# Strassen's seven products for 18 of the 22 units of an MLP's up projection

## The chip, the cores and the metric

One core of a Trainium2 chip runs the whole kernel. Every weight matrix comes from the chip's memory by DMA. The metric is the device time in microseconds (us) of one execution, as the median of several runs.

## The reference, cut to what matters

A decoder trunk of two layers over 512 tokens of 1024 features: a mixer of three kinds of attention, cross-attention, and a gated MLP with a causal convolution of width 3. The change touches the MLP's first half only, the up projection to 2 x 2816 columns, the convolution and the gate:

```python
def conv_ffn(h, w_up, conv_w, conv_b, w_down):
    u = h @ w_up
    a, b = u[..., :D_FF], u[..., D_FF:]
    a = lax.conv_general_dilated(a, conv_w[:, None, :].astype(a.dtype), window_strides=(1,),
                                 padding=[(CONV_WIDTH - 1, 0)], dimension_numbers=('NWC', 'WIO', 'NWC'),
                                 feature_group_count=D_FF) + conv_b
    return (jax.nn.gelu(a) * b) @ w_down
```

## The kernel before

Each float32 matrix product is made of three products in the type fp32r: an operand x is split into a high half (x rounded by a copy to fp32r) and a low half (x minus the high half), and `three` runs low x high, high x low and high x high into the same bank. The low half of a weight is made by GpSimd (POOL) with one subtraction (`low_half`, L795), the high half by ScalarE (ACT, `cast_halves`, L937).

Weights stream in units of 1 MB, 70 for each layer. A unit lands in one of two places of `raw` (its DMA is issued by SP at L746, once the unit before last has its low halves), is split into `w_hi` and `w_lo`, and is used by TensorE (PE). The up projection is units 36 to 57 (`U_UP` 36, `U_DOWN` 58): an even unit gives two columns of 128 features of a (values for the convolution), the odd unit behind it the two columns of b (the gate) at the same place. In `cols_gemm` the 128 x 128 weight block stands in the array and all 512 tokens of the normalised, transposed activations move through it (`a_hi`, `a_lo`), 8 blocks of the 1024 inputs for each column: 48 matmuls of 512 columns for a unit, into two PSUM banks. Only the first pair, units 36 and 37, runs in two halves of 256 tokens (`up_hi`, `up_lo`), since it starts while the second half of the activations is still being made.

VectorE (DVE) applies the three taps of the convolution to each column f straight out of its bank (L1687 to L1689, one tensor_scalar and two scalar_tensor_tensor into `conv`), ACT the gelu into `gel` (L1244), and DVE multiplies gate and gel into `gT` (L1676). The down projection, units 58 to 69, reads gT, split by ACT (`g_parts`) and DVE (`g_rest`, L1670). Three of those splits are made within the loop over up columns.

Each engine works through its own queue in the written order. Semaphores hold an instruction until another engine's work is done, and what is queued behind it on its engine waits too. The chunk of code that lays down a queue is one block for each engine (sync, gpsimd, scalar, vector, tensor); the order of the loops in the block is the order on the engine.

## Time and profile before

| | us |
|---|---|
| median of 3 runs | 1682.44 (1682.21 to 1682.44) |
| span of the profiled execution, first to last instruction | 1680.4 |
| PE busy in it | 1666.1 |
| POOL busy | 841.7 |
| ACT busy | 725.6 |
| DVE busy | 655.7 |

A profile is one execution, taken by the hardware profiler; its own time outside the span is not shown, and the median of the runs is 2.0 us above the span. Busy time of an engine is the sum of its instructions; matmuls overlap, and so PE's rate is better read from the starts of its matmuls. A row of the timeline gives the start, the length, the engine, the line, the operation, what it wrote from what, and how many equal instructions it merges. "Idle before" with a name says how long the engine did nothing before that and what released it. PEld is the load of weights into the array, which lies beside PE's matmuls.

### The profile page before, as it was taken

Reading aid. Unit: us, or ns where it says so; the run is one execution under the profiler, and the core shown is the slowest. Engines: PE = TensorE matmul, PEld = TensorE weight load, DVE = VectorE, ACT = ScalarE, POOL = GpSimd, SP = SyncE. Lnnn points to the kernel's source line nnn. Section 1 sums busy time; section 2 is a strip of 40 time slices with the busy share of each in tenths; the row PEclk is TensorE's granted clock in tenths of the full one; section 3 lists DMA queues with packets and bytes.
Section 4 is the critical chain, followed back from the end, with each engine's and each line's share of the span. In section 5 each row is a group of like instructions: output and inputs, shape, how many; then the busy total and the mean of one; then the engine's idle time right before and its main releaser. Section 6 shows DMA issues by size and latency. Waiting matters only on the chain.

```text
span 1680.4 us, 23253 instructions
## 1 busy us (share of the span) xinstructions
PE 1666.1 (99%) x9217; PEld 1366.6 (81%) x9217; DVE 655.7 (39%) x1423; ACT 725.6 (43%) x1386; POOL 841.7 (50%) x553
## 2 busy tenths in 40 slices
PE   9999999999999999999999999999999999999998
PEld 7888776888898888888888887768888988888886
DVE  3454665163272222311233456652442622232113
ACT  6326777363361222232362367764543522222322
POOL 4447667463443444445623567665634344443552
PEclk9999999999999999999999999999999999999999
DMA  6234111242232223232323340122413223332322
GB/s 227 76 96 137 51 27 52 80 146 75 64 99 96 85 95 100 76 125 100 110 93 100 93 139 27 26 53 87 163 50 109 81 75 101 100 101 75 106 95 75
DMA packets 101191, 154.15 MB, mean 92 GB/s; under 512 B 4396, under 2 KB 76380, under 8 KB 101084
## 3 DMA queue, kind: packets, MB, share of 16 engines
q1 hardware_dynamic: 98572, 147.16, 26.9%
q10 hardware_dynamic: 2512, 5.51, 0.9%
q8 instruction: 74, 1.21, 0.3%
q14 instruction: 33, 0.27, 0.1%
HBM read 150.56 MB, written 2.10 MB: 91 GB/s over the span
## 4 chain that ended last, share of the span: by engine, by line
PE 95%; ACT 1%; issue 1%; DVE 1%; POOL 1%; DVEq 0%; ACTq 0%; POOLq 0%
PE banks L1730 27%; PE banks L1732 27%; PE banks L1731 27%; PE banks L2045 4%; PE banks L2098 4%; PE banks L2074 4%; PE banks L1858 1%; PE banks L1774 1%; DVE proj L1559 1%; PE banks L2094 0%; PE banks L2242 0%; PE banks L1762 0%; POOL w_lo L795 0%; ACT w_hi L937 0%; ACT rows L906 0%
## 5 line engine op out<-in xcount | busy, mean ns | idle before, releaser
L795 POOL TENSOR_TENSOR w_lo<-raw,w_hi 128x1024 fp32r<-128x1024 f32 (+2 forms) x262 | 629.1, 2421 | 656.2 <-ACT w_hi L937 643.5
L937 ACT ACTIVATE w_hi<-raw 128x1024 fp32r<-128x1024 f32 (+2 forms) x264 | 259.8, 1028 | 643.4 <-PE banks L1732 635.5
L1730 PE MATMUL banks<-w_hi,a_lo 128*128 128x512 f32 (+1 forms) x864 | 332.5, 385 | 0.1
L1732 PE MATMUL banks<-w_hi,a_hi 128*128 128x512 f32 (+1 forms) x864 | 330.1, 382 | 0.0
L1731 PE MATMUL banks<-w_lo,a_hi 128*128 128x512 f32 (+1 forms) x864 | 330.0, 382 | 0.0
L1730 PE MATMUL banks<-a_hi,w_lo 128*128 128x512 f32 x768 | 299.6, 390 | 0.0
L1732 PE MATMUL banks<-a_hi,w_hi 128*128 128x512 f32 x768 | 298.9, 389 | 0.0
L1731 PE MATMUL banks<-a_lo,w_hi 128*128 128x512 f32 x768 | 298.8, 389 | 0.0
L1730 PEld LDWEIGHTS banks<-w_hi,a_lo 128*128 128x128 f32 x864 | 162.3, 188 | 32.8 <-issue 1.7
L1732 PEld LDWEIGHTS banks<-w_hi,a_hi 128*128 128x128 f32 x864 | 162.2, 188 | 31.3
L1731 PEld LDWEIGHTS banks<-w_lo,a_hi 128*128 128x128 f32 x864 | 162.3, 188 | 30.6
L1732 PEld LDWEIGHTS banks<-a_hi,w_hi 128*128 128x128 f32 x768 | 144.1, 188 | 30.0
L1731 PEld LDWEIGHTS banks<-a_lo,w_hi 128*128 128x128 f32 x768 | 144.2, 188 | 29.8
L1730 PEld LDWEIGHTS banks<-a_hi,w_lo 128*128 128x128 f32 x768 | 144.2, 188 | 29.3
L1687 DVE TENSOR_SCALAR conv<-banks,vecs 128x512 f32<-128x512 f32 x44 | 33.0, 749 | 224.8 <-PE banks L1732 224.8
L1545 DVE CUSTOM_DVE_ANT_0 banks<-banks,causal 128x128 f32<-128x128 f32 (+3 forms) x160 | 75.5, 512 | 40.2 <-PE banks L2045 40.2
L1670 DVE TENSOR_TENSOR a_lo<-gT,a_hi 128x1024 fp32r<-128x1024 f32 x18 | 28.6, 1592 | 153.3 <-ACT a_hi L1237 153.3
L805 POOL TENSOR_SCALAR proj<-proj,rden,gates 128x128 f32<-128x128 f32 (+3 forms) x128 | 76.4, 608 | 22.9 <-DVE rden L1563 22.5
L1093 ACT ACTIVATE proj<-banks,neg_max 128x128 f32<-128x128 f32 (+3 forms) x144 | 74.6, 526 | 7.3 <-DVE neg_max L1545 7.3
L2098 PE MATMUL banks<-probT,proj 128*64 128x128 f32 x960 | 73.6, 283 | 0.2
L2074 PEld LDWEIGHTS banks<-ident,proj 128*128 128x128 f32 x440 | 46.7, 140 | 32.8 <-issue 28.7
L2074 PE MATMUL banks<-ident,proj 128*128 128x128 f32 x440 | 67.8, 284 | 0.0
(278 smaller groups left out, 2438.0 us busy)
## 6 DMA issues: line engine op xcount, KB each, us to landing
raw<-in_ffn_w_up SPq DMA_DIRECT2D x44, 1024.0 KB, 5.1
raw<-in_ffn_w_down SPq DMA_DIRECT2D x20, 1024.0 KB, 4.9
raw<-in_w_in SPq DMA_DIRECT2D x19, 1024.0 KB, 5.1
raw<-in_x_wk SPq DMA_DIRECT2D x8, 1024.0 KB, 5.3
raw<-in_x_wv SPq DMA_DIRECT2D x8, 1024.0 KB, 4.9
raw<-in_x_wq SPq DMA_DIRECT2D x8, 1024.0 KB, 5.2
raw<-in_x_wo SPq DMA_DIRECT2D x8, 1024.0 KB, 5.0
raw<-in_cmp_wk SPq DMA_DIRECT2D x4, 1024.0 KB, 5.5
```

Source lines behind the costliest of these rows:

```text
L795: inc(pool.tensor_tensor(lo_half(u, half), raw_half(u, half), hi_half(u, half).bitcast(F32), ALU.subtract), lo_made, n)
L805: inc(pool.tensor_scalar(p, p, r, gate_of(i, hp), ALU.mult, ALU.mult), scaled_pool)
L937: inc(act.activation(hi_half(u, half), raw_half(u, half), ACT.Copy), hi_made)
L1093: inc(act.activation(probs(i, hp), s_bank(i, hp, item_keys(i), key_at(i)), ACT.Exp, scale=-1.0, bias=stat(neg_max, i, hp), accum_out=stat( ...
L1545: inc(dve.tensor_tensor_reduce(x, x, causal[:, S - n:S], -1.0, 3.0e38, ALU.add, ALU.min, stat(neg_max, i, hp)), maxed)
L1687: link(dve.tensor_scalar(cv, src, wcol(2), None, ALU.mult))
L1730: pe.matmul(dst, st_lo, mv_hi, start=first, stop=False)
L1731: pe.matmul(dst, st_hi, mv_lo, start=False, stop=False)
L1732: return pe.matmul(dst, st_hi, mv_hi, start=False, stop=last)
L2045: ins = pe.matmul(s_bank(i, hp, n + extra, key_at(i) - extra), qT[half, m, P * t:P * t + P], keys(row, n, extra)[half], start=True, stop=True)
L2074: ins = pe.transpose(bank(4 + hp, P, P * k), probs(i, hp)[:, P * k:P * k + P], ident[:])
L2098: ins = pe.matmul(bank(6, P, P * t)[half], proj[:, k, col:col + HD], pT(i)[:, kg, P * k:P * k + P], start=kind != "win" and t == 0 and k = ...
```

## The change

Units 40 to 57 (`U_SEVEN` 40, `SEVENS` 18) of each layer are computed by Strassen's scheme in its Winograd form. A unit's 1024 x 256 weights are cut into four quarters of 512 x 128 (11, 12 for the second half of the inputs, 22, and the fourth inside the sums), the activations into quarters of 512 inputs x 256 tokens. Seven products of half size take the place of eight. Their weight parts are three quarters (11, 12, 22) and four sums of quarters (s1 to s4, made by DVE in `part_sum` from raw); their token parts are three quarters and four sums of quarters (`tok_sum`, made once for each layer by DVE in `token_sums` and POOL in `token_sum_3`). All parts are split into a high half (ACT, `part_high`, `token_high`) and a low half (weights: POOL, `part_low` and `part_22_low`, 7 subtractions of 128x512 for a unit; before it was 2 of 128x1024). Sums are written into the place that the low half then takes (`w_sum` lies on `w_lo`). There are 8 places (`HELD`), refilled in the order of use.

The seven products of a unit go into four half banks c11 to c22. Between products DVE and ACT keep and add intermediate results: `keep_first` (ACT) copies c11, `keep_sixth` and `keep_fifth` (DVE) add it to c21 and c12, `make_22`, `make_12` and `make_21` (DVE) and `make_11` (ACT) finish the four quarters of the result. For a value unit (w even) the finished quarters go to gT in SBUF, for a gate unit (w odd) they stay in PSUM or are written back to it. The three taps of a column from f = 4 on read gT instead of a bank, all on DVE. The gates read PSUM as before. The order of DVE, ACT, POOL and PE is written out in a loop over w; `piece_hi`, `piece_lo`, `part_summed`, `part_spent` and others tie them. Units 36 to 39 and all other stages stay as they were; units 38 and 39 get banks 2 and 3, 6 and 7 as before.

```diff
+U_SEVEN, SEVENS = 40, 18
+HELD = 8
...
+PARTS = ("11", "s2", "s1", "12", "s3", "s4")
+HI_PARTS = ("11", "s1", "s2", "12", "s3", "s4")
+SUMS = ("s1", "s2", "s4", "s3")
...
-        w_lo = new("w_lo", [P, RING, UW], F32R)
+        WL = region(RING * UW * 4)
+        w_lo = view("w_lo", [P, RING, UW], F32R, WL)
+        w_sum = view("w_sum", [P, RING, UW], F32, WL)
...
+        def tokens_done(w, name):
+            if w % 2:
+                return half_bank(w, name)
+            at = 256 * (name in ("c12", "c22"))
+            return gT[:, column(w, name in ("c21", "c22")), at:at + 256]
...
-                    sp.wait_ge(lo_made.sem, l * 2 * UNITS + 2 * (u + 1))
+                    if U_SEVEN + 2 <= u < U_SEVEN + SEVENS + 2:
+                        w = u - 2 - U_SEVEN
+                        sp.wait_ge(piece_lo.sem, piece_lo.at(l, nth(PARTS, w, "12")))
+                        sp.wait_ge(part_22_lo.sem, part_22_lo.at(l, w + 1))
...
+                    pool.tensor_tensor(tok_sum[2][:], hi, other_hi, ALU.subtract)
+                    inc(pool.tensor_tensor(tok_spare[1][:], lo, other_lo, ALU.subtract), tok_3_part)
+                    pool.wait_ge(tok_3_part.sem, tok_3_part.at(l, 1))
+                    inc(pool.tensor_tensor(tok_sum[2][:], tok_sum[2][:], tok_spare[1][:], ALU.add), tok_3_summed)
+                    pool.wait_ge(tok_hi_made.sem, tok_hi_made.at(l, 3))
+                    inc(pool.tensor_tensor(tok_lo[2][:], tok_sum[2][:], tok_hi[2][:].bitcast(F32), ALU.subtract), tok_3_lo_made)
...
+                def part_low(w, part):
+                    u = U_SEVEN + w
+                    pool.wait_ge(piece_hi.sem, piece_hi.at(l, nth(HI_PARTS, w, part)))
+                    hi, lo = part_of(w_hi, w, part), part_of(w_lo, w, part)
+                    if part in ("11", "12"):
+                        src = quarter(u, part == "12", 0)
+                    elif part == "s4":
+                        src = s4_sum[:]
+            else:
+                        src = part_of(w_sum, w, part)
+                    if part in ("s1", "s2"):
+                        pool.wait_ge(part_summed.sem, part_summed.at(l, nth(SUMS, w, part) + 1))
+                    inc(pool.tensor_tensor(lo, src, hi.bitcast(F32), ALU.subtract), piece_lo)
...
+                    if u == U_SEVEN:
+                        token_sum_3()
+    for w in range(SEVENS):
+                            part_low(w, "11")
+                            if w:
+                                part_22_low(w - 1)
+                            for part in PARTS[1:]:
+                                part_low(w, part)
+                        part_22_low(SEVENS - 1)
...
+                    wait_place(act, l, w, part)
+                    ins = act.activation(part_of(w_hi, w, part), src, ACT.Copy)
+                    inc(ins, part_22_hi if part == "22" else piece_hi)
...
+                token_high(0)
+                token_high(1)
+                gelu_of(0)
+                gelu_of(1)
+                token_high(2)
+                gelu_of(2)
+                for part in HI_PARTS[:4]:
+                    part_high(0, part)
+                gelu_of(3)
+                for part in HI_PARTS[4:]:
+                    part_high(0, part)
+                token_high(3)
+    for w in range(SEVENS):
+                    after_value, more = w % 2 == 1, w + 1 < SEVENS
+                    keep_first(w)
+                    part_high(w, "22")
+                    if more:
+                        part_high(w + 1, "11")
+                    if more:
+                        for part in ("s1", "s2", "12"):
+                            part_high(w + 1, part)
+                    if after_value:
+                        gelu_of(column(w, 0))
+                    if more:
+                        part_high(w + 1, "s3")
+                    if after_value:
+                        gelu_of(column(w, 1))
+            else:
+                        make_11(w)
+                    if more:
+                        part_high(w + 1, "s4")
+                    if w in (10, 12, 14):
+                        g_parts((w - 10) // 2)
...
+                    src = bank(up_bank(jp, 0) + b) if jp < 2 else gT[:, f, :]
...
+                    dve.tensor_tensor(tok_sum[0][:], part(a_hi, 0, 1), part(a_hi, 0, 0), ALU.subtract)
+                    link(dve.tensor_tensor(spare, part(a_lo, 0, 1), part(a_lo, 0, 0), ALU.subtract))
+                    inc(dve.tensor_tensor(tok_sum[0][:], tok_sum[0][:], spare, ALU.add), tok_summed)
+                    for n, i, j in ((1, 1, 1), (3, 1, 0)):
+                        before = tok_sum[(n - 1) // 2]
+                        dve.wait_ge(tok_summed.sem, tok_summed.at(l, 1 + n // 2))
+                        link(dve.tensor_tensor(tok_sum[n][:], part(a_hi, i, j), before[:], ALU.subtract))
+                        inc(dve.tensor_tensor(tok_sum[n][:], tok_sum[n][:], part(a_lo, i, j), ALU.add), tok_summed)
...
+                    if part == "s4":
+                            if w:
+                            dve.wait_ge(piece_lo.sem, piece_lo.at(l, nth(PARTS, w - 1, "s4")))
+            else:
+                        wait_place(dve, l, w, part)
+                    if part == "s1":
+                        dve.wait_ge(raw_landed[u % RING], landed(l, u))
+                        ins = dve.tensor_tensor(dst, quarter(u, 0, 1), quarter(u, 1, 1), ALU.add)
+                    elif part == "s2":
+                        dve.wait_ge(part_summed.sem, part_summed.at(l, nth(SUMS, w, "s1")))
+                        ins = dve.tensor_tensor(dst, s1, quarter(u, 0, 0), ALU.subtract)
+                    elif part == "s4":
+                        dve.wait_ge(part_summed.sem, part_summed.at(l, nth(SUMS, w, "s2")))
+                        ins = dve.tensor_tensor(dst, quarter(u, 1, 0), s2, ALU.subtract)
+            else:
+                        ins = dve.tensor_tensor(dst, quarter(u, 0, 0), quarter(u, 0, 1), ALU.subtract)
+                    inc(ins, part_summed)
...
+                def keep_sixth(w):
+                    wait_spent(dve, l, w, "s2")
+                    dve.wait_ge(kept_1.sem, kept_1.at(l, w + 1))
+                    inc(dve.tensor_tensor(keep_16[:], half_bank(w, "c21"), keep_1[:, w % 2, :], ALU.add), kept_16)
+                def keep_fifth(w):
+                    wait_spent(dve, l, w, "s1")
+                    inc(dve.tensor_tensor(keep_15[:], half_bank(w, "c12"), keep_1[:, w % 2, :], ALU.add), kept_15)
+                def make_22(w):
+                    wait_spent(dve, l, w, "s3")
+                    dve.wait_ge(kept_15.sem, kept_15.at(l, w + 1))
+                    inc(dve.tensor_tensor(tokens_done(w, "c22"), half_bank(w, "c21"), keep_15[:], ALU.add), made_22)
+                def make_12(w):
+                    wait_spent(dve, l, w, "s4")
+                    dve.wait_ge(kept_16.sem, kept_16.at(l, w + 1))
+                    inc(dve.tensor_tensor(tokens_done(w, "c12"), half_bank(w, "c12"), keep_16[:], ALU.add), made_12)
+                def make_21(w):
+                    wait_spent(dve, l, w, "22")
+                    inc(dve.tensor_tensor(tokens_done(w, "c21"), half_bank(w, "c21"), keep_1[:, w % 2, :], ALU.add), made_21)
+                def columns(w, b):
+                    (gate if w % 2 else conv_taps)(column(w, b))
...
+                token_sums()
+                conv_taps(0)
+                token_low(0)
+                token_low(1)
+                conv_taps(1)
+                gate(0)
+                gate(1)
+                conv_taps(2)
+                for part in SUMS[:3]:
+                    part_sum(0, part)
+                conv_taps(3)
+                part_sum(0, "s3")
+                gate(2)
+                gate(3)
+    for w in range(SEVENS):
+                            if w:
+                        make_12(w - 1)
+                        columns(w - 1, 0)
+                        make_21(w - 1)
+                    if w == 0:
+                        dve.wait_ge(tok_hi_made.sem, tok_hi_made.at(l, 4))
+                        inc(dve.tensor_tensor(tok_lo[3], tok_sum[3][:], tok_hi[3].bitcast(F32), ALU.subtract), tok_lo_made)
+                    keep_sixth(w)
+                    if w + 1 < SEVENS:
+                        part_sum(w + 1, "s1")
+                        part_sum(w + 1, "s2")
+                    keep_fifth(w)
+                    if w + 1 < SEVENS:
+                        part_sum(w + 1, "s4")
+                        part_sum(w + 1, "s3")
+                            if w:
+                        columns(w - 1, 1)
+                    make_22(w)
...
+                def product(w, part, name, mv_hi, mv_lo, first=False):
+                    st_hi, st_lo = part_of(w_hi, w, part), part_of(w_lo, w, part)
+                    for k in range(4):
+                        ins = three(half_bank(w, name), st_hi[:, k, :], st_lo[:, k, :], mv_hi[:, k, :], mv_lo[:, k, :],
+                                    first and k == 0, k == 3, True)
+                    inc(ins, unit_used if part == "22" else part_spent)
+                def product_4(w):
+                    pe.wait_ge(part_22_lo.sem, part_22_lo.at(l, w + 1))
+                    pe.wait_ge(made_22.sem, made_22.at(l, w + 1))
+                    if w == 0:
+                        pe.wait_ge(tok_lo_made.sem, tok_lo_made.at(l, 3))
+                    product(w, "22", "c21", tok_hi[3], tok_lo[3])
...
+    for w in range(SEVENS):
+                    wait_banks(w, "c11")
+                    pe.wait_ge(piece_lo.sem, piece_lo.at(l, nth(PARTS, w, "11")))
+                    product(w, "11", "c11", tokens_of(a_hi, 0, 0), tokens_of(a_lo, 0, 0), True)
+                            if w:
+                        product_4(w - 1)
+                    if w == 0:
+                        pe.wait_ge(tok_lo_made.sem, tok_lo_made.at(l, 2))
+                    pe.wait_ge(piece_lo.sem, piece_lo.at(l, nth(PARTS, w, "s2")))
+                    wait_banks(w, "c21")
+                    product(w, "s2", "c21", tok_hi[1], tok_lo[1], True)
+                    pe.wait_ge(piece_lo.sem, piece_lo.at(l, nth(PARTS, w, "s1")))
+                    wait_banks(w, "c12")
+                    product(w, "s1", "c12", tok_hi[0], tok_lo[0], True)
+                    pe.wait_ge(piece_lo.sem, piece_lo.at(l, nth(PARTS, w, "12")))
+                    pe.wait_ge(kept_1.sem, kept_1.at(l, w + 1))
+                    product(w, "12", "c11", tokens_of(a_hi, 1, 0), tokens_of(a_lo, 1, 0))
+                    pe.wait_ge(piece_lo.sem, piece_lo.at(l, nth(PARTS, w, "s3")))
+                    pe.wait_ge(kept_16.sem, kept_16.at(l, w + 1))
+                    if w == 0:
+                        pe.wait_ge(tok_3_lo_made.sem, tok_3_lo_made.at(l, 1))
+                    product(w, "s3", "c21", tok_hi[2], tok_lo[2])
+                    pe.wait_ge(piece_lo.sem, piece_lo.at(l, nth(PARTS, w, "s4")))
+                    pe.wait_ge(kept_15.sem, kept_15.at(l, w + 1))
+                    product(w, "s4", "c12", tokens_of(a_hi, 1, 1), tokens_of(a_lo, 1, 1))
+                product_4(SEVENS - 1)
```

## Rows read from the trace of the kernel before

**Rows 1.** The page: busy time of TensorE, and the chain by engine.

```profile
PE 1666.1 (99%) x9217; PEld 1366.6 (81%) x9217; DVE 655.7 (39%) x1423; ACT 725.6 (43%) x1386; POOL 841.7 (50%) x553
...
PE 95%; ACT 1%; issue 1%; DVE 1%; POOL 1%; DVEq 0%; ACTq 0%; POOLq 0%
```

**Rows 2.** Stretch: length; busy us of PE, PEld, DVE, ACT, POOL; clock; DMA.

```profile
521.30:717.20 195.90, 195.90 (x866) 162.22 (x865) 56.68 (x75) 50.31 (x59) 84.37 (x36) 1.00 0.29 95
```

**Rows 3.** Timeline of ACT, two units in a row: start, us, engine, line.

```profile
579.98 2.01 ACT L937 ACTIVATE w_hi<-raw 128x1024 fp32r<-128x1024 f32 x2 [8.26 <-PE banks L1732]
...
590.86 2.01 ACT L937 ACTIVATE w_hi<-raw 128x1024 fp32r<-128x1024 f32 x2 [8.26 <-PE banks L1732]
```

**Rows 4.** Timeline of PE in the first up pair, 63 starts apart.

```profile
481.36 0.28 PE L1730 MATMUL banks<-a_hi,up_lo 128*128 128x256 f32 x1
...
488.84 0.28 PE L1730 MATMUL banks<-a_hi,up_lo 128*128 128x256 f32 x1
```

**Rows 5.** Timeline of POOL: two low halves of 128x512.

```profile
711.25 2.55 POOL L795 TENSOR_TENSOR w_lo<-raw,w_hi 128x512 fp32r<-128x512 f32 x2 [5.70 <-ACT w_hi L937]
```

**Rows 6.** ACT by line and form: xcount, busy us, mean ns, idle before.

```profile
L1244 ACT ACTIVATE gel<-conv,vecs 128x512 f32<-128x512 f32 x44 | 31.2, 709 | 2.3 <-DVE conv L1689 2.3
...
L937 ACT ACTIVATE w_hi<-raw 128x512 fp32r<-128x512 f32 x8 | 4.6, 620 | 16.5 <-PE banks L1732 16.5
```

**Rows 7.** DVE by line and form, the kinds that the change uses.

```profile
L1688 DVE SCALAR_TENSOR_TENSOR conv<-banks,vecs,conv 128x511 f32<-128x511 f32 x44 | 33.0, 750 | 1.6
...
L1676 DVE TENSOR_TENSOR gT<-gel,banks 128x512 f32<-128x512 f32 x44 | 30.0, 681 | 55.4 <-PE banks L1732 55.4
...
L1631 DVE TENSOR_TENSOR xpT_lo<-banks,xpT_hi 128x256 fp32r<-128x256 f32 x32 | 13.4, 419 | 3.0 <-ACT xpT_hi L1197 0.8
...
L1376 DVE TENSOR_TENSOR proj_r<-raw,proj_r 128x512 fp32r<-128x512 f32 x1 | 0.7, 691 | 5.9 <-ACT proj_r L947 5.9
```

**Rows 8.** Timeline: rotary products beside POOL, and one in the second layer without.

```profile
45.96 5.03 POOL L795 TENSOR_TENSOR w_lo<-raw,w_hi 128x1024 fp32r<-128x1024 f32 x2 [10.17 <-ACT w_hi L937]
46.11 2.62 DVE L1302 TENSOR_TENSOR rope_tmp<-proj,cos_t 128x256 f32<-128x256 f32 x1
48.65 2.62 DVE L1303 TENSOR_TENSOR rope_tmp<-proj,sin_t 128x256 f32<-128x256 f32 x1
...
874.48 0.42 DVE L1302 TENSOR_TENSOR rope_tmp<-proj,cos_t 128x256 f32<-128x256 f32 x1
```

**Rows 9.** Timeline: POOL undisturbed beside a tap, and disturbed by a low part.

```profile
602.88 4.76 POOL L795 TENSOR_TENSOR w_lo<-raw,w_hi 128x1024 fp32r<-128x1024 f32 x2 [6.12 <-ACT w_hi L937]
603.25 0.75 DVE L1689 SCALAR_TENSOR_TENSOR conv<-banks,vecs,conv 128x510 f32<-128x510 f32 x1
...
624.64 5.22 POOL L795 TENSOR_TENSOR w_lo<-raw,w_hi 128x1024 fp32r<-128x1024 f32 x2 [6.12 <-ACT w_hi L937]
...
626.67 0.92 DVE L1670 TENSOR_TENSOR first_lo<-gT,first_hi 128x512 fp32r<-128x512 f32 x1 [5.76 <-ACT first_hi L1237]
```

**Rows 10.** One line's durations (min/median/max ns), and scans with and without POOL beside them.

```profile
L1354 DVE TENSOR_SCALAR rows<-h,rstd x16: 752/754/2840, 338.3 to 1320.9; 128x1024 f32<-128x1024 f32 x16
...
187.55 2.96 DVE L1559 TENSOR_TENSOR_SCAN proj<-relu_z,proj 128x384 f32<-128x384 f32 x2
...
1076.47 2.27 DVE L1559 TENSOR_TENSOR_SCAN proj<-relu_z,proj 128x384 f32<-128x384 f32 x2
```

**Rows 11.** Loads (us to landing); DVE tensor-tensor of 1024; timeline where the stage begins.

```profile
raw<-in_ffn_w_up SPq DMA_DIRECT2D x44, 1024.0 KB, 5.1
...
L1575 DVE TENSOR_TENSOR a_lo<-oT,a_hi 128x1024 fp32r<-128x1024 f32 x4 | 4.9, 1220 | 6.7 <-ACT a_hi L1124 6.7
...
491.70 2.78 DVE L1370 SCALAR_TENSOR_TENSOR a_lo<-banks,vecs,a_hi 128x256 fp32r<-128x256 f32 x5 [0.32 <-ACT a_hi L982]
...
494.99 9.45 POOL L795 TENSOR_TENSOR w_lo<-raw,w_hi 128x1024 fp32r<-128x1024 f32 x4 [15.83 <-ACT w_hi L937]
```

**Rows 12.** Waits of PE: us in total, times, longest; the longest of all.

```profile
PE banks L1722 <- POOL ident L772: 2.5, 1, 2.5
```

## What the change should do to the time

> **What bounds the kernel now.** I read the page's busy line and its chain of waits first: TensorE is busy 99% of the span and holds 95% of the chain [rows 1]. The stretch view of the 18 units that the change touches says the same: 195.90 of 195.90 us PE, DVE 56.68, ACT 50.31, POOL 84.37 [rows 2]. One unit lasts 10.88 us (start to start of ScalarE's casts [rows 3]), that is 48 matmuls of 512 columns at 226.7 ns, and all its other work lies beside that. So a unit gets shorter if TensorE gets less work and if the others stay under TensorE's time.
>
> **What TensorE gains.** A unit becomes 7 products of 4x3 matmuls of 256 columns: 84 instead of 48. That shape runs in the trace, weight load for each, in the first up pair: 63 of them start between 481.36 and 488.84 us, 118.7 ns each [rows 4]. 84 x 118.7 = 9.97 us a unit; a product takes 1.42 us. A pair of units (they come in pairs, values then gates) falls from 21.76 to 19.94 us, 1.82 us less; 18 pairs in both layers: 33 us. That is all that there is to win.
>
> **What the others get, per pair.** POOL: 14 low halves of 128x512; two cost 2.55 us [rows 5], 1.28 each, 17.9 us. ACT: 14 casts at 0.62, two gelus at 0.71 [rows 6], three PSUM copies of 256 columns, none longer than a gelu: under 12.3 us; no bound. DVE: eight part sums (0.69, tensor-tensor of 512 [rows 7]) 5.5 us; ten 256-column sums out of PSUM at 0.42, 4.2; two gates at 0.68, 1.4; two columns of three taps. The taps were 0.75 each from PSUM [rows 7]; their source is now gT in SBUF. The first of three should run like rows<-h, whose fastest 1024 took 752 ns [rows 10], so some 0.42 for 512; the other two 0.75. Taps 3.8, DVE 15 us a pair. By busy time alone each engine lies under 19.94, and the change wins.
>
> **What busy time hides.** DVE and POOL exclude each other in some instructions. POOL does two 1024 halves in 5.03 us instead of 4.76 [rows 8], and two DVE products of 256 elements that it meets take 2.62 us each, where the first of the two lines takes 0.42 when POOL rests: each waited for one whole POOL instruction, and POOL got in between them. A 512 low part on DVE (0.69 alone) took 0.92 and set POOL back 0.46 (5.22 against 4.76) [rows 9]. Instructions whose one tensor input is PSUM are not touched: a tap of 0.75 inside a POOL half that still took its 4.76 [rows 9]. The single-input rows<-h is (752 to 2840 ns), and a scan with two SBUF inputs (2.96 for two against 2.27) [rows 10].
> [...]
>
> So of DVE's work per pair 14 instructions now collide with POOL's 14: eight part sums, two first taps, four later taps. The two-input taps' price is unseen: nothing, or 0.46 to POOL and a POOL part (1.28) to DVE, as tensor-tensor. I take the latter, as the scan has two inputs too. Sharing alone: 17.9 + 12 x 0.46 + 2 x 0.2 (half the data time of a first tap) = 23.8 us. That is already over 21.76.
>
> **Order makes it longer.** I followed the queues for a pair, in steady state, with these durations. Two kinds of DVE iteration alternate.
> Iteration with taps (w odd): ten colliding instructions. POOL has parts waiting all along, and gets one in before each, except before s3's sum, since the low half of s2 is told to wait for s4's sum. Nine parts x 1.28 = 11.5; between them holds of 0.2 (twice), 0.46 (five times), 1.07 (s4 and s3 together) and the last tap's 0.6, about 4.4; then make_22, 0.4. Sum 16.3 us. The PSUM sums in between hide behind POOL's parts. make_22 is last in DVE's queue, and TensorE's product 22 waits for it, while all else on TensorE is in order behind: about 4.4 us idle in front of it.
> Iteration with gates (w even): make_22 to product 22 and s2's product, 2 x 1.42 and two hand-overs of 0.1 and 0.25; keep_sixth 0.42 (3.6); s1's sum behind a POOL part (4.5); s2's (6.2); keep_fifth (6.6); s4 (7.25); s3 (7.85); gate (8.55); make_22: 9.0 us.
> A pair: 25.3 us, 3.5 over before, POOL busy 17.9 of it, TensorE 19.9. Loads don't matter: each has some 8 us after the previous unit's last low part, and lands in 5.1 [rows 11].
>
> **Entry and end of the stage.** DVE's token sums are seven tensor-tensors of 1024 (1.22 alone [rows 11]) from 494.6 us, when a_lo is made. POOL starts its four plain halves at 494.99 [rows 11], and three token sums follow. The first sum is through, then six collide: 6 x (2.38 + 0.98, POOL's setback by one of 1024 worked out like 0.46) = 20.2, to 516. Behind them in DVE's queue: taps of f=0 (2.3), two token low parts (2.5), taps of f=1 (2.3): 523.1. ACT then gelu, token_high(2): 525. DVE's gates and taps of f=2: 527; ACT's gelu, cast of part 11: 528.4; POOL 1.28: the first product at 530, where unit 39 ends at 521.3: 8.7 us of nothing for TensorE, which before never waited over 2.5 us [rows 12]. The first pair, with the last token parts in front of keep_sixth, I get 30.4 us long (8.7 over). Without collisions the sums end at 503 and the entry costs about 2. At the end: product 22 after the last make_22 1.5, g_rest's three collisions 3, the last gates 1.
> A layer: 8.7 + 30.4 + 8 x 25.3 + 5.5 = 247 against 195.8, 51 more; two layers 102.
> The profiled execution spans 1680.4; the runs' median is 1682.44, 2.0 more. 1680.4 + 102 + 2.0 = **1785 us**.
>
> **Rivals.**
> (a) Port costs little, TensorE remains the bound: faster. It is one mechanism, that DVE and POOL overlap as their busy sums suggest; it decides if a collision costs DVE under about 0.2 us instead of 1.28. Then 1682 - 33 + 4 = 1654. All of [rows 8 to 10] speak against it. [...]
> (b) Later taps do not collide: four collisions fewer, about 4 x 0.95 = 3.8 less a pair, near 21.5, so only entry and end remain: about 1716.
> (c) Sharing is the only bound, order costs nothing: 23.8 a pair, 1785 - 18 x 1.5 = 1757.
> (d) POOL wins also in front of s3's sum: one collision more in each iteration, 1.9 a pair: 1819.
> (e) TensorE's clock, 1.00 in the stretch view [rows 2], falls in the gaps of 4.4 us. No row shows a gap like this (2.5 at most [rows 12]), so its price lies between nothing and 256 columns at 1.2 GHz, 213 ns, for the two products after each gap: 2 x 12 x (213 - 119) = 2.3 a pair, 1825. [...]
> (f) Gain and collisions cancel (21.7 a pair, entry hidden), within 0.2%: 1682.
>
> **How the numbers follow.** Forecast 1785 with its own width of 25: 0.55. (a) 0.05, (b) 0.08, (c) 0.10, (d) 0.10, (e) 0.10, (f) 0.02. A measurement of this kernel can tell about 0.2% from no change. Faster 0.05, within 0.2% 0.02, slower 0.93. A range from 1740 to 1830 takes in the forecast, (c), (d), (e) and leaves out (a), (b), (f), 0.15.
>
> **What would show it.** Right: in the stretch after 521 us TensorE's share falls to about 80%, its longest waits name DVE's make_22; POOL's mean for a low part rises above 1.6 us, DVE's part sums to about 1.5 and later taps likewise, make_ and keep_ sums stay at 0.42; pairs last 25 us; first product near 530. Wrong: part sums at 0.69 beside a busy POOL (a); later taps at 0.75 beside it (b); waits on POOL alone (c); a granted clock under 1.00 (e).

## The result, and the profile after

The changed kernel takes 1767.8 us (median of four runs, 1764.2 to 1772.6) against 1682.35 before: ratio 1.051, 95% interval 1.0493 to 1.0527. Its profiled execution spans 1762.4 us, 82.0 more than the one before. The predicted time was 1785 us, 17 too many. TensorE is busy 95% of the span instead of 99% [rows 1], GpSimd 62% and DVE 55%:

```profile
PE 1672.1 (95%) x10513; PEld 1431.6 (81%) x10513; DVE 978.1 (55%) x1767; ACT 821.7 (47%) x1628; POOL 1084.8 (62%) x741
```

What TensorE waited for (us in total, times, longest); before, the longest wait of all was 2.5 us [rows 12]:

```profile
PE banks L2096 <- DVE banks L2004: 54.0, 16, 5.1
PE banks L2096 <- DVE keep L1998: 8.6, 15, 1.1
PE banks L2096 <- POOL w_lo L999: 7.7, 2, 3.9
```

L2004 is make_22, L1998 keep_fifth, and w_lo the low half of the first part at the entry, once a layer. DVE and GpSimd by line and form (xcount, busy us, mean ns, idle before):

```profile
L1943 DVE SCALAR_TENSOR_TENSOR conv<-gT,vecs,conv 128x511 f32<-128x511 f32 x36 | 57.8, 1606 | 1.3
L1942 DVE TENSOR_SCALAR conv<-gT,vecs 128x512 f32<-128x512 f32 x36 | 44.5, 1236 | 2.1 <-ACT gT L1455 0.6
L1981 DVE TENSOR_TENSOR w_sum<-w_sum,raw 128x512 f32<-128x512 f32 x36 | 39.5, 1096 | 3.8
...
L1984 DVE TENSOR_TENSOR s_sum<-raw,w_sum 128x512 f32<-128x512 f32 x36 | 30.2, 838 | 0.1
...
L1998 DVE TENSOR_TENSOR keep<-banks,keep 128x256 f32<-128x256 f32 x36 | 14.9, 415 | 0.6 <-PE banks L2098 0.6
```

```profile
L999 POOL TENSOR_TENSOR w_lo<-w_sum,w_hi 128x512 fp32r<-128x512 f32 x108 | 167.6, 1564 | 69.6 <-DVE s_sum L1984 69.6
```

A later tap, 0.75 us from PSUM [rows 7], takes 1.61 from SBUF, a low half 1.56 instead of 1.28 [rows 5], while the sums out of PSUM stay at 0.42. The first tap of a column, which has one SBUF input only, takes 1.24 on average, where 0.49 is its undisturbed time (shown with the run of fills below). One iteration with taps shows how, DVE first, GpSimd under it (start, us, engine, line):

```profile
619.79 0.42 DVE L2010 TENSOR_TENSOR gT<-banks,keep 128x256 f32<-128x256 f32 x1 [1.02 <-PE banks L2098]
620.31 1.25 DVE L1942 TENSOR_SCALAR conv<-gT,vecs 128x512 f32<-128x512 f32 x1
621.60 1.67 DVE L1943 SCALAR_TENSOR_TENSOR conv<-gT,vecs,conv 128x511 f32<-128x511 f32 x1
623.31 1.67 DVE L1944 SCALAR_TENSOR_TENSOR conv<-gT,vecs,conv 128x510 f32<-128x510 f32 x1
...
625.56 1.11 DVE L1978 TENSOR_TENSOR w_sum<-raw 128x512 f32<-128x512 f32 x1
626.78 1.61 DVE L1981 TENSOR_TENSOR w_sum<-w_sum,raw 128x512 f32<-128x512 f32 x1
...
628.65 0.68 DVE L1984 TENSOR_TENSOR s_sum<-raw,w_sum 128x512 f32<-128x512 f32 x1
629.25 0.68 DVE L1986 TENSOR_TENSOR w_sum<-raw 128x512 f32<-128x512 f32 x1
629.85 1.52 DVE L1942 TENSOR_SCALAR conv<-gT,vecs 128x512 f32<-128x512 f32 x1
631.40 1.65 DVE L1943 SCALAR_TENSOR_TENSOR conv<-gT,vecs,conv 128x511 f32<-128x511 f32 x1
633.09 1.63 DVE L1944 SCALAR_TENSOR_TENSOR conv<-gT,vecs,conv 128x510 f32<-128x510 f32 x1
634.64 0.42 DVE L2004 TENSOR_TENSOR banks<-banks,keep 128x256 f32<-128x256 f32 x1
```

```profile
621.24 1.48 POOL L999 TENSOR_TENSOR w_lo<-w_sum,w_hi 128x512 fp32r<-128x512 f32 x1
622.69 1.74 POOL L999 TENSOR_TENSOR w_lo<-s_sum,w_hi 128x512 fp32r<-128x512 f32 x1
624.39 1.74 POOL L999 TENSOR_TENSOR w_lo<-raw,w_hi 128x512 fp32r<-128x512 f32 x1
626.09 1.75 POOL L1004 TENSOR_TENSOR w_lo<-raw,w_hi 128x512 fp32r<-128x512 f32 x1
629.47 3.04 POOL L999 TENSOR_TENSOR w_lo<-w_sum,w_hi 128x512 fp32r<-128x512 f32 x2 [1.63 <-DVE s_sum L1984]
```

The two take turns: the tap that starts at 621.60 ends at 623.27, 0.55 us behind GpSimd's part (621.24 + 1.48 = 622.72), the next at 624.98, 0.55 behind the next part (624.43), and GpSimd's parts take 1.74 in between. From 627.84 to 629.47 GpSimd waits for s4's sum, and the two sums in that hole take 0.68. TensorE's stretches (length; busy us of PE, PEld, DVE, ACT, POOL; clock):

```profile
619.00:631.00 12.00, 11.52 (x97) 11.35 (x96) 10.94 (x12) 4.41 (x9) 10.37 (x7) 1.00 0.17 50
631.00:635.00 4.00, 0.98 (x9) 0.78 (x7) 3.93 (x5) 0.25 (x1) 4.00 (x4) 0.89 0.34 117
635.00:640.00 5.00, 4.80 (x22) 4.83 (x23) 1.51 (x4) 2.30 (x5) 4.64 (x4) 0.50 0.01 3
640.00:645.00 5.00, 5.00 (x40) 5.00 (x39) 3.88 (x6) 1.78 (x3) 1.40 (x2) 0.90 0.63 210
```

TensorE stood for 3.22 us before it could start behind make_22 (634.64), at 635.20. Then it ran at a granted clock of 0.50: its matmuls of 256 columns start 213 ns apart (25 starts from 635.77 to 640.89) where [rows 4] has 118.7, 22 of them in 5 us, and 40 in the next 5. In the stretch of [rows 2] the clock before was 1.00.

### The profile page after: what moved, and what is told of

The parts are those of the page before. It is cut to its first block and busy times, and to the rows that moved or that the text cites. A ratio compares the mean times of both kernels' runs of the same rounds, so it can differ in the third digit from the quotient of the medians.

```text
span 1762.4 us, 27429 instructions
## 1 busy us (share of the span) xinstructions
PE 1672.1 (95%) x10513; PEld 1431.6 (81%) x10513; DVE 978.1 (55%) x1767; ACT 821.7 (47%) x1628; POOL 1084.8 (62%) x741
## 3 DMA queue, kind: packets, MB, share of 16 engines
q1 hardware_dynamic: 98572, 147.16, 25.3%
## 5 line engine op out<-in xcount | busy, mean ns | idle before, releaser
L920 POOL TENSOR_TENSOR w_lo<-raw,w_hi 128x1024 fp32r<-128x1024 f32 (+2 forms) x190 | 463.1, 2456 | 406.9 <-ACT w_hi L1112 394.1
L1112 ACT ACTIVATE w_hi<-raw 128x1024 fp32r<-128x1024 f32 (+2 forms) x192 | 187.4, 1018 | 323.3 <-PE banks L2098 316.1
L2096 PE MATMUL banks<-a_hi,w_lo 128*128 128x256 f32 (+1 forms) x768 | 247.4, 322 | 70.6 <-DVE banks L2004 54.0
L2098 PE MATMUL banks<-a_hi,w_hi 128*128 128x256 f32 (+1 forms) x768 | 243.7, 317 | 0.0
L2097 PE MATMUL banks<-a_lo,w_hi 128*128 128x256 f32 (+1 forms) x768 | 243.6, 317 | 0.0
L999 POOL TENSOR_TENSOR w_lo<-w_sum,w_hi 128x512 fp32r<-128x512 f32 x108 | 167.6, 1564 | 69.6 <-DVE s_sum L1984 69.6
L2096 PE MATMUL banks<-tok_hi,w_lo 128*128 128x256 f32 x432 | 128.3, 297 | 3.8 <-DVE keep L1993 3.8
L2097 PE MATMUL banks<-tok_lo,w_hi 128*128 128x256 f32 x432 | 127.7, 296 | 0.0
L2098 PE MATMUL banks<-tok_hi,w_hi 128*128 128x256 f32 x432 | 126.9, 294 | 0.0
L999 POOL TENSOR_TENSOR w_lo<-raw,w_hi 128x512 fp32r<-128x512 f32 x72 | 112.2, 1559 | 2.1 <-ACT w_hi L1442 1.8
```

The lines of the kernel that those rows point to most:

```text
L920: inc(pool.tensor_tensor(lo_half(u, half), raw_half(u, half), hi_half(u, half).bitcast(F32), ALU.subtract), lo_made, n)
L999: inc(pool.tensor_tensor(lo, src, hi.bitcast(F32), ALU.subtract), piece_lo)
L1112: inc(act.activation(hi_half(u, half), raw_half(u, half), ACT.Copy), hi_made)
L2096: pe.matmul(dst, st_lo, mv_hi, start=first, stop=False, skip_group_check=shared)
L2097: pe.matmul(dst, st_hi, mv_lo, start=False, stop=False, skip_group_check=shared)
L2098: return pe.matmul(dst, st_hi, mv_hi, start=False, stop=last, skip_group_check=shared)
```

## The experiments

The theory, called the lock below: DVE's instructions with two SBUF inputs, and the first taps, exclude GpSimd's low halves and are excluded by them; DVE's order puts the taps in front of make_22; the entry and the clock add to it. The rivals are those of the prediction. Times are medians of at least four runs, with the kernel before at 1682.2 to 1682.4 beside them. A pair is read from make_22's starts in DVE's timeline, always from the first even unit to the last in the first layer, which is eight pairs. In the changed kernel they run from 542.0 to 748.6, 25.8 a pair. Some expectations read the pair up to the layer's last, shorter unit instead, and so have 22.1, 21.4, 21.3 and 20.9 where it is 22.4, 21.7, 21.7 and 21.2 here.

### Taps from PSUM

```diff
         def tokens_done(w, name):
...
-            return gT[:, column(w, name in ("c21", "c22")), at:at + 256]
+            return value_column(name in ("c21", "c22"))[:, at:at + 256]     # bank 3, bank 7
...
-                    src = bank(up_bank(jp, 0) + b) if jp < 2 else gT[:, f, :]
+                    src = bank(up_bank(jp, 0) + b) if jp < 2 else value_column(b)
```

> The value units' finished columns go to two PSUM banks that TensorE does not write (3 and 7) instead of gT, so the six taps of a pair read PSUM and have one SBUF input at most. Lock theory: later taps return to 0.75 us, the six collisions of the tap iteration go, eight of 14 are left; sharing alone is then 14 x 1.28 + 8 x 0.46 = 21.6 us a pair, the gap before product 22 falls under 1 us and the clock stays at 1.00. Pair 22, time 1768 - 18 x 3.7 = 1701 us, 1685 to 1715. Rival, the tap itself is slow beside a busy GpSimd whatever it reads: taps stay at 1.6 us, time 1768 within 5. Rival, part sums take over what the taps give back (GpSimd's queue as it is): pair above 24, time above 1745.

Waits that keep the two banks from being overwritten too early go with it. 1705.4 us, ratio 1.0137 (1.0120 to 1.0154): 62 us of the 85 lost came back. A pair takes 22.4 (541.85 to 720.98). All taps are at 0.75 again, beside a GpSimd that is even busier (131.1 of the 150 us from 560 on, 122.6 in the changed kernel); the waits for make_22 are half of what they were:

```profile
L1948 DVE SCALAR_TENSOR_TENSOR conv<-banks,vecs,conv 128x511 f32<-128x511 f32 x44 | 33.0, 750 | 1.6
```

```profile
PE banks L2108 <- DVE banks L2013: 23.9, 16, 2.1
```

So it was the taps' reading from SBUF beside GpSimd that cost, as the prediction had chosen between nothing and a whole GpSimd part. Rival (b) falls. All six taps moved at once: the run doesn't part the four later taps (two SBUF inputs, 1.60 to 0.75) from the two first ones (one input, 1.24 to 0.75), and its 62 us hold the clock's share too, which was 1.00 from 560 to 710 us and 0.93 in the changed kernel.

### make_22 ahead of the last taps

```diff
-                    if w:
+                    if w and w % 2 == 0:
                         columns(w - 1, 1)
                     make_22(w)
+                    if w % 2:
+                        columns(w - 1, 1)
```

> In the iterations with taps make_22 goes ahead of the second column's three taps in DVE's queue; nothing else changes. Order theory: the wait of TensorE for make_22 (3.4 us, once a pair) goes, since make_22 comes 4.9 us earlier (three taps of 1.63); the taps move into the time of the gate iteration, where GpSimd was idle for part of the time; sharing's 23.8 us a pair is what stays. Time 1768 - 18 x 1.7 = 1737 us, 1725 to 1750, granted clock 1.00 in the stage. [...]

1744.1 us, ratio 1.0367 (1.0351 to 1.0382), 24 less than the changed kernel; the clock stayed at 1.00 from 560 to 710 us, and a pair takes 24.3 (541.8 to 736.5). The wait for make_22 went (54.0 to 0.6 us), but most of it came back under other names (TensorE's waits; the first two were 12.4 together before, the third did not show):

```profile
PE banks L2098 <- DVE keep L1998: 29.2, 33, 1.4
PE banks L2098 <- DVE keep L1993: 12.8, 6, 3.3
PE banks L2098 <- ACT keep L1450: 11.1, 15, 1.5
```

The order had its price. The pair is 1.5 us shorter, just what the prediction put on it (25.3 against 23.8 by sharing alone), but that holds the clock's share as well. Against the next run, whose clock hardly falls either (0.99 from 560 to 710 us; 25.4 a pair), the order alone makes 1.0 to 1.1. The four pairs from 566.12 to 661.40 take 23.8 each, which is the prediction's sharing alone. Rival (c) falls: sharing was not the only bound.

### Work in the gap

```diff
                 def product_4(w):
+                    if w % 2:
+                        for _ in range(24):
+                            pe.matmul(bank(3, 256), a_hi[:, 0, 0:P], a_hi[:, 0, 0:256], start=True, stop=True)
```

> 24 matmuls of 256 columns into a bank that nobody reads are put ahead of product 22's wait in each iteration with taps: 24 x 118.7 ns = 2.85 us of TensorE work where it waits 3.4 us on average. Clock theory: the granted clock stays at 1.00 through the stage, the products behind the gap take 119 instead of 213 ns for each matmul, the gate iteration returns from 9.5 to 11.3 us towards 9.0: 0.5 to 1.5 us a pair less, time 1740 to 1760. Rival, DVE's queue sets the pair and the slow products hide beside it: 1768 within 4. Rival, the fillers are not hidden in every iteration: up to 18 x 2.85 = 51 us more.

1760.1 us, ratio 1.0463 (1.0448 to 1.0479): 7.7 us less, although TensorE does 432 matmuls more. Behind the gap the clock is now 1.00, and 44 matmuls fit where 22 did:

```profile
635.00:640.00 5.00, 5.00 (x44) 5.00 (x44) 3.19 (x5) 1.79 (x5) 3.85 (x3) 1.00 0.02 3
```

Rival (e) is real, but small: 7.7 / 18 = 0.43 us a pair, not 2.3. By make_22's starts a pair takes 25.4 instead of 25.8 (541.91 to 744.93). The fillers cost something too: in each layer's last unit, where there is hardly a gap, the down projection starts 5.2 us behind make_22 (754.69 to 759.92) instead of 2.8. That the price is small fits the waits for keep_fifth and keep_sixth, which grew from 12.4 to 16.1 us: a faster TensorE waits for DVE a little later.

### Low halves that read nothing

```diff
-                    inc(pool.tensor_tensor(lo, src, hi.bitcast(F32), ALU.subtract), piece_lo)
+                    inc(pool.memset(lo.bitcast(F32), 0.0), piece_lo)
```

The same for part 22.

> GpSimd fills each low half of the 18 units with zeros (a write of 512 columns that reads nothing) instead of subtracting; the low halves are left out of the result. Sums, taps, casts and all waits stay. Lock theory, with the lock for instructions that read: part sums fall to 0.69 us, later taps to 0.75, first taps to about 0.42, DVE needs 15 us a pair, TensorE sets the pair at 20.0 and its clock stays at 1.00. The entry keeps its 8 us. Time 1682 - 33 + 2 x (8 + 3) = 1671 us, 1660 to 1682. Rival, hand-overs between the engines and the order of DVE's queue set the pair, not the lock: make_22 is still waited for, pair above 24, time above 1740. Rival, taps are slow because their source is in SBUF: taps stay at 1.6, sums at 0.69, time near 1710. Rival, writing alone locks too: sums at 0.69 plus what a fill lasts, time in between.

1664.2 us, ratio 0.9892 (0.9878 to 0.9907). A pair takes 20.1 (538.1 to 698.6 for eight), TensorE's time. DVE's and GpSimd's lines from 540 to 700 us:

```profile
L1943 DVE SCALAR_TENSOR_TENSOR conv<-gT,vecs,conv 128x511 f32<-128x511 f32 x16 | 12.0, 751 | 0.6
...
L1981 DVE TENSOR_TENSOR w_sum<-w_sum,raw 128x512 f32<-128x512 f32 x16 | 11.1, 692 | 1.7
```

```profile
L999 POOL MEMSET w_lo<- 128x512 f32 x97 | 50.8, 550 | 102.1 <-DVE s_sum L1984 52.4 <-ACT w_hi L1442 49.7
```

Same instructions on DVE, same SBUF sources, same order and same hand-overs: without GpSimd's reading, later taps cost 0.75 and sums 0.69, and make_22 is not waited for in the stage. The order costs something only because the taps are long. A fill is shorter than a subtraction as well (0.55 us against 1.28), so rows are needed in which one lies beside DVE's instructions. In this run, DVE and then GpSimd:

```profile
566.15 0.69 DVE L1986 TENSOR_TENSOR w_sum<-raw 128x512 f32<-128x512 f32 x1
566.76 0.66 DVE L1942 TENSOR_SCALAR conv<-gT,vecs 128x512 f32<-128x512 f32 x1
567.46 0.75 DVE L1943 SCALAR_TENSOR_TENSOR conv<-gT,vecs,conv 128x511 f32<-128x511 f32 x1
...
579.63 0.49 DVE L1942 TENSOR_SCALAR conv<-gT,vecs 128x512 f32<-128x512 f32 x1
```

```profile
566.15 2.21 POOL L999 MEMSET w_lo<- 128x512 f32 x4 [3.28 <-DVE s_sum L1984]
...
576.22 1.95 POOL L999 MEMSET w_lo<- 128x512 f32 x4 [3.28 <-DVE s_sum L1984]
```

The sum and the later tap that lie within the four fills (566.15 to 568.36) take their undisturbed 0.69 and 0.75. Over both layers of this run the 36 second taps (L1943) take 0.750 to 0.754 us, with fills beside them or not, and s3's 36 sums 0.68 to 0.69; in the changed kernel the same tap has a median of 1.66, and s3's sum takes up to 1.78. So what these instructions, with two SBUF inputs, exclude here is the subtraction, which reads, and not the fill. The first tap, with one SBUF input, meets the fills all the same: it takes 0.66 instead of 0.49, and the four fills 2.21 instead of the 1.95 of four with no first tap among them.

### The entry

Only the start of the stage: in DVE's queue the six taps of the first two columns stand one by one between the token sums, and the first part sums follow; GpSimd makes part 11's low half ahead of its token sums.

```diff
-                token_sums()
-                conv_taps(0)
...
+                between = [taps_of(0)] * 3 + [taps_of(1)] * 3
+                for n, _ in enumerate(token_sums()):
+                    if n < 6:
+                        next(between[n])
```

> Only the entry of the stage changes: the six taps of the first two columns, which read PSUM, stand one by one between DVE's seven token sums, where DVE waits for GpSimd anyway; the first unit's part sums come before the gates; GpSimd makes part 11's low half before its token sums and the third token low half after the first low halves of parts; ScalarE's casts follow. Entry term: TensorE's 7.8 us without work before the first product fall to about 2.5 (s2's low half still has to queue behind token sums), 5 a layer, time 1768 - 10 = 1758 us, 1748 to 1764. Rival, the sums of the lock set the entry and what is won there is waited for at the next product: 1768 within 3. Rival, all 7.8 us go: 1752.

1765.95 us, ratio 1.0498 (1.0482 to 1.0514): 1.9 less, not 10, and with runs of the changed kernel from 1764.2 to 1772.6 that is not told from nothing. TensorE's waits from 515 to 560 us show why:

```profile
PE banks L2111 <- DVE banks L2014: 5.0, 1, 5.0
PE banks L2111 <- POOL w_lo L1001: 3.1, 1, 3.1
```

The wait at the entry had been 3.9 us a layer, not 7.8. The first product now starts behind unit 39 without one, but 3.1 of it moved to the fifth product, s3's, at 534.67: GpSimd stood idle for 7.4 us until part 11's cast, which waits for unit 38's buffer, and its token sums came that much later. That the entry is only 3.9 us is a mistake of the prediction (below), and this expectation took it over.

### Taps from PSUM and make_22 early

Both edits; part 22 of the gate units goes to bank 3, since the taps still read bank 7 when make_22 runs.

```diff
             if w % 2:
-                return half_bank(w, name)
+                return bank(3, 256) if name == "c22" and w < SEVENS - 1 else half_bank(w, name)
```

> The taps read PSUM, as before in this study, and make_22 goes ahead of the second column's taps in the tap iterations; the gates' part 22 goes to bank 3, so the second column's gate is two instructions of 256. With six collisions fewer a pair lasts 22.1 us (eight pairs and a half from 541.8 to 729.8), of which TensorE waits for make_22 1.3 on average. Lock as the bound: 14 x 1.28 + 8 x 0.46 = 21.6 us a pair, at most 0.5 less, time 1705 - 9 = 1696 us, 1690 to 1705. Rival, order as the bound: the whole wait goes, 20.7 a pair, time 1681. Rival, the longer gate and the moved taps delay the gate iteration as much: 1705 within 3.

1694.4 us, ratio 1.0074 (1.0057 to 1.0091). A pair takes 21.7 (541.77 to 715.42), where sharing alone gives 21.6. GpSimd is busy 144.2 of the 150 us from 560 on: with all 14 low halves it is full.

### All together, with part 12's low half on DVE

```diff
                     make_22(w)
+                    if w + 1 < SEVENS:
+                        low_here(w + 1, "12")
```

> All together: taps read PSUM, make_22 ahead of the taps, the entry with interleaved taps, and the low half of part 12 (from the second unit on) on DVE behind make_22 instead of on GpSimd. GpSimd then has 12 low halves a pair and DVE ten colliding instructions: 12 x 1.28 + 10 x 0.46 = 20.0 us, DVE 15.7 + 1.4 + 0.2 = 17.3, TensorE 19.9. If the lock, the order and the entry are all that keeps the gain away: pair 20.3, entry 3, end 3, time 1682 - 33 + 18 x 0.4 + 2 x 6 = 1668 us, 1658 to 1682, the first version faster than the kernel before. Rival, DVE waits take over (its low halves stand in its own way): pair 21.7 or more, time above 1692.

1688.4 us, ratio 1.0036 (1.0023 to 1.0049), 20 over the expectation; a pair still takes 21.7 (539.70 to 713.07). Most of the 6 us that it is faster than the version before come from the entry: make_22 of the first unit starts at 539.70 instead of 541.77. This stretch (columns as above) shows the engine that is full now:

```profile
560.00:710.00 150.00, 143.07 (x1167) 140.90 (x1166) 142.99 (x205) 72.45 (x134) 128.38 (x84) 1.00 0.31 99
```

DVE 143.0, GpSimd 128.4. DVE's low halves took 1.12 us each, not 0.69, and s2's sums 1.6: they wait in DVE's own queue for GpSimd's parts. The sum had counted how long each shuts out the other, but an engine that works in order and stands waiting loses that time as well.

### The first tap on ScalarE, with and without DVE's low half

Two versions: ScalarE makes each value column's first tap from PSUM (0.68 us), and at the entry GpSimd's token sums come first again; in the second version all low halves are GpSimd's.

```diff
+                def first_tap(f):
...
+                    inc(act.activation(conv[:, f % 3, :], value_column(b), ACT.Copy, scale=vecs[:, 64 + 44 + f:65 + 44 + f]), tapped)
```

> The version with everything together, and two edits more: the first of the three taps of each value column is made by ScalarE from PSUM (a copy with a scale), and at the entry GpSimd makes its token sums before part 11's low half, where it stood idle for 7 us in the version before, and DVE makes the first part sums before the token low halves. In that version DVE was busy 47.7 of 50 us and a pair took 21.3 us; two taps of 0.75 a pair go from it. If DVE's time (its own and its waits for GpSimd) is now the bound: pair 20.3 (lock 12 x 1.28 + 10 x 0.46 = 20.0, TensorE 19.9), 1688 - 18 x 1.0 = 1670, entry 1 to 3 us a layer less: 1666 us, 1660 to 1678, faster than the kernel before. Rival, the lock's waits grow by what the taps give back, as it happened when one low half of each unit went to DVE (21.4 to 21.3 a pair): 1684 to 1688.

> The same, but all 14 low halves of a pair on GpSimd again. Lock as the bound: 14 x 1.28 + 8 x 0.46 = 21.6 a pair, as in the version with taps from PSUM and make_22 early (21.4), whatever DVE gives away: 1688 us, 1682 to 1692. If DVE's own work is the bound instead, the pair falls by the two taps' 1.5 to 20.0 and the time to 1664. Together with the run before this tells whether the low halves on DVE are worth anything once DVE has room.

1681.7 us, ratio 0.9997 (0.9988 to 1.0007), a pair of 21.2 (539.46 to 709.06); and 1692.1 us, ratio 1.0060 (1.0045 to 1.0075), a pair of 21.8 (539.41 to 714.00). The second one's stretch:

```profile
560.00:710.00 150.00, 142.26 (x1162) 139.83 (x1161) 124.06 (x177) 81.77 (x149) 143.42 (x98) 1.00 0.30 99
```

DVE fell to 124 us and nothing was won, since GpSimd is full at 143.4. So the two limit by turns: with 14 low halves GpSimd, with 12 DVE, and only with both relieved does the pair come nearer to TensorE's 20. The first version's expectation (1666) was too low by 16. TensorE still waited for keep_fifth in nine places, 6.9 us in the layer; the next run goes after that.

### keep_fifth ahead of s2's sum

```diff
                         part_sum(w + 1, "s1")
+                        if w % 2:
+                            keep_fifth(w)
                         part_sum(w + 1, "s2")
-                    keep_fifth(w)
+                    if w % 2 == 0 or w + 1 == SEVENS:
+                        keep_fifth(w)
```

At the entry the first s3 sum follows s4's, and two casts and a copy go ahead of a gelu.

> On the version with the first tap on ScalarE (1681.7 us, a pair of 20.9): in the tap iterations keep_fifth goes in front of s2's sum in DVE's queue, since TensorE's fourth product waited 6.9 us in nine places for it, once a tap iteration; at the entry the first s3 sum follows s4's, and ScalarE's casts of s3 and s4 and its first copy (awaited for 3.3 us) go ahead of the fourth gelu. If DVE's order is what is left, both waits go: 2 x (6.9 + 1 to 3) = 16 to 20 us less, 1664 us, 1660 to 1672, faster than the kernel before by 1%. Rival, the two-way lock is what is left and the wait moves to make_22 or to the next keep: 1682 within 3. In between: half of the wait goes, 1673.

1678.15 us, ratio 0.9975 (0.9966 to 0.9984): faster than the kernel before, by 4 us, though this step gave 3.5 us where 16 to 20 were expected. The waits for keep_fifth fell from 6.9 to 3.4 us in the layer, but the pair hardly got shorter: 21.2 in the first layer as before (538.49 to 708.25), 21.1 instead of 21.3 in the second. So the wait for keep_fifth was not what held the pair; what does is not shown. In the steady part make_22 comes every 10.3 us (602.78 to 623.42 for two), where TensorE's work is 9.97. The entry's wait stayed, under another name (TensorE's waits in the stage):

```profile
PE banks L2185 <- DVE keep L2067: 3.4, 8, 0.9
PE banks L2185 <- issue: 2.9, 1, 2.9
```

## Why the prediction was right, and where it was not

The direction and the mechanism held: TensorE stopped being the bound, make_22 was the wait, and the fill that reads nothing gave back 104 us. The time was 17 us lower than predicted. The layer, in the prediction's own terms, from make_22's starts (558.36, 739.96, 758.42) and TensorE's rows in the first layer:

| term | predicted, us | measured, us |
|---|---|---|
| TensorE idle ahead of the first product | 8.7 | 3.9 |
| first product to make_22 of unit 1 | 30.4 | 29.1 |
| seven pairs | 177.1 | 181.6 |
| the last pair | 25.3 | 18.5 |
| after the last make_22 | 5.5 | 2.8 |
| stage, over the kernel before | +51 | +40 |

The terms leave 11 us a layer less than predicted, 22 in two. The profiled execution is 82.0 us over the one before, 1.8 more than twice these rows give, and makes 1764.4 with the 2.0 us around it; the median of the runs lies 3.4 above that. That is how 22 become 17.

**The entry's beginning was misread.** The first product was predicted at 530 and came at 529.25. But the prediction let unit 39 end at 521.3 us, the start that it had chosen for the stretch of [rows 2]. A stretch in which TensorE is busy throughout does not show where a unit ends. TensorE's timeline does, in the kernel before and after:

```profile
721.16 0.39 PE L1730 MATMUL banks<-w_hi,first_lo 128*128 128x512 f32 x1
```

```profile
524.99 0.39 PE L2098 MATMUL banks<-a_hi,w_hi 128*128 128x512 f32 x1
529.25 0.55 PE L2096 MATMUL banks<-a_hi,w_lo 128*128 128x256 f32 x1 [3.87 <-POOL w_lo L999]
...
761.24 0.47 PE L2096 MATMUL banks<-w_hi,first_lo 128*128 128x512 f32 x1 [0.33 <-issue]
```

Before, the down projection starts at 721.16, which is 18 x 10.88 behind 525.3; so unit 39 ends 4 us later than was taken, and the 8.7 us of nothing are 3.9. That is 9.6 us of the 22 in two layers. The hand-made part was good: the token sums were put at 3.36 us each to 516, and took 3.30 to 3.43 to 515.7.

**The last pair is shorter.** The sum took all eight further pairs alike. The last tap iteration has no part sums for a next unit and GpSimd runs out of parts, so its second column's later taps took 0.75 and the pair 18.5 instead of 25.3: 6.8 us a layer. Behind it, 2.8 instead of 5.5, since g_rest stands beside the down projection. These two are 19 us in both layers. The same tap from the same SBUF source is at 0.75 here because GpSimd has nothing left to do.

**The steady pair is a little longer,** 25.9 against 25.3, +4.5 us a layer, and two terms that the pair had not counted make more than that. In the run with fillers, where the clock over them was 0.99 instead of 0.93, the same seven pairs take 177.9 (558.38 to 736.25): 3.7 of the 181.6 go with the clock. And three of the seven hold a split of gT for the down projection on DVE (g_rest, 0.96, 0.96 and 2.31 us in that run), which the prediction had only behind the last make_22: they take 25.65, 25.66 and 26.50, where the three pairs ahead of them take 24.73 each, 3.6 us a layer more. Without both, a pair is half a microsecond shorter than the 25.3. The tap iteration shown above was 16.28 us (make_22 at 618.36 and 634.64) where 16.3 was predicted (15.2 to 17.8 among those before the last), with another make-up than was worked out: eight of DVE's ten colliding instructions met a part, not nine, since s4's sum too ran in GpSimd's hole. The gate iteration's two hand-overs, 0.1 and 0.25 us, were the author's estimates; the one behind the tap iteration above shows 0.14 from make_22's end (635.06) to product 22 (635.20) and 0.24 from the end of s2's product, by the start of the next at 640.46, to keep_sixth (640.70). The gate iterations, 9.0 predicted, took 8.7 to 11.3: the collisions of s1's and s2's sums that the sum counts were mostly not there (0.68 and 0.69 at 614.4 and 615.2, GpSimd idle), and TensorE's slow products took their place. So part of the agreement is luck: errors of opposite sign, within an iteration and within the pair.

**Point by point.** TensorE's gain of 1.82 us a pair: right, the fill gives pairs of 20.1 against 21.76. Later taps collide: right (1.61 us on average beside the subtraction, 0.75 beside the fill, and 0.75 from PSUM). The first tap, with one SBUF input, was rightly counted as colliding (1.24 on average, 0.49 alone where 0.42 was taken); the 0.2 us for which it was to hold GpSimd up were an estimate, half of that 0.42, and four fills with a first tap among them lasted 0.26 longer than four without. The order term of 1.5 a pair: about 1.0 by the run with make_22 early, at a clock of 1.00 against 0.99 with the fillers; the 1.5 that it seems to give holds the clock's share, which the prediction had as rival (e). PSUM sums untouched: right, 0.41 to 0.43 in every run. Signs: TensorE's share of the stage 130.1 of 150 us, 87%, not 80%, since slow matmuls count as busy (22 of them as 4.80 of 5 us); low halves 1.56, not over 1.6; part sums 0.84 to 1.10 on average, not 1.5, since many of them meet no part. Rivals: (a), (b) and (f) fall by the taps (the port of (a) is the author's word; what the two engines share is not shown, only that a tap takes 1.61 instead of 0.75), (c) by the order; (d) did not happen in general, as s3's sum mostly ran behind s4's at 0.68; (e) happened at about a fifth of its upper price (0.43 to 0.5 of 2.3). The 213 ns of that price, 256 columns at 1.2 a nanosecond, stood in no row of the kernel before; they are what the changed kernel's matmuls show behind the gap at 635.20.

What stays open: the four runs of the changed kernel spread by 0.5%, more than any other here, at granted clocks of 0.977 to 0.982, and the longer the run, the lower its clock (1764.2 us at 0.982, 1772.6 at 0.977). That its clock falls by chance more or less often would do this, but was not tried. Nor is it shown what keeps the best version's pair at 21.2 instead of 20.1.

## What to carry to other kernels

Here fewer matmuls lost 85 us as long as what replaced them made DVE and GpSimd shut each other out (later taps 1.61 instead of 0.75 us, low halves 1.56 instead of 1.28). So count, for each stage, the DVE instructions with two SBUF inputs, those with one that ran like the first taps here (1.24 instead of 0.49), and GpSimd's that read, lay them out in queue order, and first try to feed DVE from PSUM (62 of the 85 us here, the clock's share in it). When the loss is taken back, look at each engine's own queue again: after the lock came DVE's order, then GpSimd's 14 low halves and DVE's own time by turns, and 18 x 1.82 = 33 us of gain for TensorE ended as 4. Before a gap is costed, find its two ends in TensorE's own rows.

## What the runs showed of the hardware

- Run of fills: a fill by GpSimd (128x512) had a median of 0.53 us. Beside such fills DVE's later taps took 0.75 us and s3's sums 0.69, as they did alone. Changed kernel: beside the subtraction of the same tile, which reads, later taps had medians of 1.64 and 1.66, and s2's sum took 1.61 (626.78), 0.69 where GpSimd rested (615.2).
- First tap, a tensor-scalar with one SBUF input: in the run of fills 0.49 us alone and 0.66 among four fills, which lasted 2.21 us instead of 1.95; in the changed kernel, beside subtractions, 1.24 on average. In the run with the taps from PSUM all 44 first taps took 0.74 to 0.75, while GpSimd was busy 131.1 of the 150 us from 560 on.
- Changed kernel: TensorE idle for 3.22 us up to 635.20, then a granted clock of 0.50 from 635 to 640 (22 matmuls of 256 columns, 213 ns apart), and 0.90 from 640 to 645. In the run with matmuls that nobody reads, 1.15 us of that pause were left, the clock was 1.00 there (44 matmuls from 635 to 640), and the kernel was 7.7 us faster.
- A scalar-tensor-tensor of DVE with two SBUF inputs (a later tap) took 1.67 us beside GpSimd's subtractions at 621.60, a tensor-tensor (s2's sum) 1.61 at 626.78; alone they took 0.75 and 0.69. The prediction had no row for the first.
